# Compressed scores of a sparse attention: eight pieces behind the tiles of the query stage, or one block in front of the value projections

## The diff under test

`CompressedSoftmax.tensor` becomes `tensor_step`, which `nq` calls at the end of each of its steps. Step i of `nq` makes the eight matmuls of pair i-5, so that the pairs 0 to 7 stand behind the steps 5 to 12. The waits for the compressed keys and values stand in front of pair 0, the wait for the normalised pair in front of each pair. The number of matmuls, their operands, banks and semaphores stay. The code of VectorE, ScalarE, GpSimd and the DMA queues is the same, and so is their order.

```diff
--- before.py
+++ after.py
@@ -1582,28 +1582,32 @@
         self.p_ready = k.sem("compressed_probs")
         self.done = k.sem("compressed_scaled")
 
-    def tensor(self, pe):
-        k = self.k
-        self.waits(pe)
-        for half in range(2):
-
-            banks = self.ts[2 * half:2 * half + 2]
+    BEHIND = 5
+
+    def tensor_step(self, pe, step):
+
+        k, pair = self.k, step - self.BEHIND
+        if pair < 0:
+            return
+        half, j = pair // 4, pair % 4
+        banks = self.ts[2 * half:2 * half + 2]
+        if pair == 0:
+            self.waits(pe)
+        if j == 0:
             for t in banks:
                 k.open_aux(pe, t)
-            for j in range(4):
-                pair = 4 * half + j
-                self.wait_q(pe, pair)
-                g = pair // 2
-                slot = (g % 2) * 2 + g // 2
-                for i in range(NT):
-                    for e in range(2):
-                        at = (j * NT + i) * NCMP
-                        mm = pe.matmul(k.aux(banks[e])[:, at:at + NCMP],
-                                       self.q[e * HD:(e + 1) * HD, pair, i * P:(i + 1) * P],
-                                       self.keys[e * HD:(e + 1) * HD, slot * NCMP:(slot + 1) * NCMP],
-                                       start=True, stop=True)
-                        if j == 3 and i == NT - 1:
-                            mm.then_inc(k.aux_full, 1)
+        self.wait_q(pe, pair)
+        g = pair // 2
+        slot = (g % 2) * 2 + g // 2
+        for i in range(NT):
+            for e in range(2):
+                at = (j * NT + i) * NCMP
+                mm = pe.matmul(k.aux(banks[e])[:, at:at + NCMP],
+                               self.q[e * HD:(e + 1) * HD, pair, i * P:(i + 1) * P],
+                               self.keys[e * HD:(e + 1) * HD, slot * NCMP:(slot + 1) * NCMP],
+                               start=True, stop=True)
+                if j == 3 and i == NT - 1:
+                    mm.then_inc(k.aux_full, 1)
 
     def vector_step(self, dve, i):
         k, n = self.k, HQ * NT
@@ -1806,7 +1810,7 @@
         super().__init__(k, after)
         self.outs, self.src, self.raw, self.dst, self.gain, self.mean, self.span = outs, src, raw, dst, gain, mean, span
         self.mt, self.roots, self.ahead, self.beside = [], [], len(ahead.us) if ahead else 0, beside
-        self.filler, self.hosted = filler, None
+        self.filler, self.hosted, self.scores = filler, None, None
         if filler is not None:
             self.then = filler
         for i in range(outs + 1):
@@ -1848,6 +1852,8 @@
                 mm.then_inc(k.acc_full, 1)
             if self.beside is not None:
                 self.beside.tensor_step(pe, i)
+            if self.scores is not None:
+                self.scores.tensor_step(pe, i)
 
     def convert_second(self, eng, convert):
         if not self.ahead:
@@ -3875,7 +3881,7 @@
         cs = CompressedSoftmax(k, q2, keys, comp, gate, cmx, nq.wait_dst,
                                cmp_.wait_done, tb.wait_ready)
         pvs = SplitTokens(k, xs6, [wide_tokens(k, vs[b]) for b in range(2)], after=nq, lo_used="gate_input_lo_used")
-        pvs.beside = cs
+        nq.scores = pvs.beside = cs
         spread = Spread(k, pvs, kraw, kd, lambda e: (pvs.wait_lo_used(e), nq.wait_dst(e, DT_ + 3)))
         pairs = []
         for pair in range(DT_):
```

## The program it belongs to

```python
# q: 16 query heads of 64, RMS-normalised per head; k_cmp: 31 compressed keys for each of 4 key heads
s_c = jnp.einsum('bqghd,bngd->bgqhn', qb, k_cmp).astype(jnp.float32) * scale
s_c = s_c + group_bias(rel_table, t5_bucket(t[:, None] - cmp_end[None, :])[None, None])
p_c = masked_softmax(s_c, (cmp_end[None, :] <= t[:, None])[None, None, :, None, :])
o_c = jnp.einsum('bgqhn,bngd->bqghd', p_c.astype(v_cmp.dtype), v_cmp)
```

## Where the time went without the edit

| quantity | value |
|---|---|
| median of 3 runs | 2051.96 us |
| lowest and highest of them | 2047.59 and 2052.47 us |
| time of the profiled execution | 2050.15 us |
| span of its trace | 2048.3 us |
| mean granted TensorE clock | 0.992 of 2.4 GHz |

### Profiler output for the unedited kernel

One profiled execution on the slowest core, in us unless ns is written; L12 is line 12 of the kernel. 1 busy time (PEld: TensorE's weight loads), 2 busy tenths in 40 slices (PEclk: granted clock), 3 DMA queues, 4 the chain that ended last, 5 costly groups with the idle time before them and its releaser, 6 DMA issues.

```text
span 2048.3 us, 31662 instructions
## 1 busy us (share of the span) xinstructions
PE 1968.6 (96%) x13058; PEld 1528.3 (75%) x13058; DVE 1129.1 (55%) x1810; ACT 801.5 (39%) x1369; POOL 445.2 (22%) x536
## 2 busy tenths in 40 slices
PE   8989999999999988889999989999999999999999
PEld 6847888888767778756787854568888678888887
DVE  5354444444577757658356755544356456566422
ACT  4264332232546533243225366653254442232211
POOL 0551000000303566642000056622221010000000
PEclk9999999999999999999999999999999999999999
DMA  5203232222233210002374100032232222322222
GB/s 187 79 21 103 87 99 93 93 93 94 101 101 135 89 56 4 5 13 85 102 219 162 63 21 1 1 113 99 87 124 81 65 91 93 103 89 96 87 93 87
DMA packets 46733, 174.91 MB, mean 85 GB/s; under 512 B 5071, under 2 KB 5455, under 8 KB 45824
## 3 DMA queue, kind: packets, MB, share of 16 engines
q1 hardware_dynamic: 43488, 154.35, 22.8%
q0 software_dynamic: 3104, 18.56, 2.7%
HBM read 166.53 MB, written 10.55 MB: 86 GB/s over the span
## 4 chain that ended last, share of the span: by engine, by line
PE 87%; DVE 5%; ACT 3%; POOL 3%; issue 2%; DMA 0%; SPq 0%; DVEq 0%; POOLq 0%; ACTq 0%
PE ps L300 22%; PE ps L301 22%; PE ps L305 22%; PE ps L2701 3%; PE ps L1425 2%; PE ps L1012 2%; PE ps L2709 2%; PE ps L1409 2%; PE ps L1689 1%; ACT arena L1520 1%; PE ps L1378 1%; DVE arena L1481 1%; DVE arena L1465 1%; PE ps L1846 1%; PE ps L3403 1%
## 5 line engine op out<-in xcount | busy, mean ns | idle before, releaser
L280 ACT ACTIVATE w_hi<-wring 128x1024 fp32r<-128x1024 f32 (+1 forms) x267 | 280.1, 1049 | 580.1 <-PE ps L305 552.5
L286 DVE TENSOR_TENSOR w_lo<-wring,w_hi 128x1024 fp32r<-128x1024 f32 (+1 forms) x267 | 333.7, 1250 | 222.9 <-ACT w_hi L280 220.5
L300 PE MATMUL ps<-ffn_input_hi,w_hi 128*128 128x512 f32 x352 | 139.5, 396 | 0.0
L301 PE MATMUL ps<-ffn_input_hi,w_lo 128*128 128x512 f32 x352 | 139.1, 395 | 0.0
L1567 POOL TENSOR_TENSOR arena<-arena 128x512 f32<-128x512 f32 (+3 forms) x160 | 111.2, 719 | 32.2 <-DVE arena L1473 27.2
L300 PE MATMUL ps<-gate_input_hi,w_hi 128*128 128x512 f32 x256 | 107.2, 419 | 6.4 <-DVE w_lo L286 4.8
L301 PE MATMUL ps<-gate_input_hi,w_lo 128*128 128x512 f32 x256 | 102.1, 399 | 0.0
L300 PE MATMUL ps<-mlp_input_hi,w_hi 128*128 128x512 f32 x256 | 101.6, 397 | 0.0
L300 PE MATMUL ps<-mlp_hi,w_hi 128*128 128x512 f32 x256 | 101.2, 395 | 0.0
L301 PE MATMUL ps<-mlp_input_hi,w_lo 128*128 128x512 f32 x256 | 101.2, 395 | 0.0
L301 PE MATMUL ps<-mlp_hi,w_lo 128*128 128x512 f32 x256 | 101.2, 395 | 0.0
(11 more groups left out here) (482 smaller groups left out, 4561.2 us busy)
## 6 DMA issues: line engine op xcount, KB each, us to landing
wring<-weights SPq DMA_DIRECT2D x276, 512.0 KB, 3.5
bias_wide_scratch<-bias_line_scratch POOLq DMA_DIRECT2D x1, 4096.0 KB, 24.5
arena<-bias_wide_scratch POOLq DMA_DIRECT2D x1, 4096.0 KB, 18.0
wring<-weights SPq DMA_DIRECT2D x9, 384.0 KB, 3.0
arena<-x_t SPq DMA_DIRECT2D x4, 512.0 KB, 6.8
xn_scratch<-arena POOLq DMA_DIRECT2D x1, 2048.0 KB, 6.8
x_scratch<-arena POOLq DMA_DIRECT2D x1, 2048.0 KB, 8.1
arena<-xn_scratch POOLq DMA_DIRECT2D x1, 2048.0 KB, 8.8
```

Of the source, the lines that this page charges most:

```text
L280: act.activation(self.w_hi[:, m % SPLIT, 0:n], self.wring[:, g % RING, 0:n], ACT.Copy).then_inc(self.w_hi_ready, 1)
L286: dve.tensor_tensor(self.w_lo[:, m % SPLIT, 0:n], self.wring[:, g % RING, 0:n], self.w_hi[:, m % SPLIT, 0:n].bitcast(F32), ALU.subtract).t ...
L300: pe.matmul(out, hi[:, c, :], src.hi[:, at + c, :], start=(at + c == 0), stop=False)
L301: pe.matmul(out, lo[:, c, :], src.hi[:, at + c, :], start=False, stop=False)
```

## Timing with the edit

Run time stayed within half a per cent, up by 0.16%.

The changed kernel takes 2053.95 us in the median of 20 runs (2050.23 to 2057.43), the kernel before in as many runs 2051.99 us (2046.18 to 2054.91). The ratio is 1.0016, with a 95% interval of 1.0009 to 1.0024: slower by 3.3 us, between 1.8 and 4.9 (the two medians lie 2.0 us apart; this text goes by the ratio, which is formed from all the runs). That is inside the 0.3% treated as no change. The forecast was 2056.5, a loss of 4.5 us on the median of the first runs, 2051.96.

A forecast was written before the change was run, and what follows sets the result against it. TensorE, busy 96%, was taken to bound the kernel. Pieces and pair 0's wait delay VectorE's tail 8.8 us, so value projections end at 1190.7 instead of 1185.0: +5.7, 2057.7, given as 2056.5 us, range 2051 to 2061.

The forecast's parts named there:

- TensorE runs through: Value projections: conversions not late, TensorE never waits, end at 1184.9, no change, 2050 to 2052 us; chance 0.14.
- The wait in front of pair 0: Query stage, behind step 5's mean: TensorE waits 1.45 us for the compressed keys VectorE writes at 1112.7.
- A piece: Sixteen narrow records behind a query step: 0.90 us plus edge gaps, 1.26 us in all; bounds 0.90 and 1.6.
- The clock in the block: Granted clock would be 1.00 where the block stood; before, 2.9 us of the block ran at 1.2 GHz.
- the clock's rival: Clock falls in the value projections' new waits; behind the second it adds 1.7 us, +7.4, 2057.6 to 2059.4; chance 0.20.
- What is late next: Mean of tile 10 and VectorE's tail 8.8 us later; TensorE idles 2.2 and 2.9 us, value projections end at 1190.7.
- The total: Whole kernel: value projections end 5.7 us later and everything behind shifts, 2057.7 us on the median; number given 2056.5.
- what the block costs today: Block of 128 records before the value projections: 8.7 us; slow clock costs about 1.4 us there, 1.9 in value products.
- Only part of the delay appears: Query stage: no wait at pair 0 (+4.2) or pieces partly hidden (+2 to +3), 2052 to 2055 us; chance 0.10.
- Faster: Over 0.3% faster; even with free pieces and waits the tail allows only 3.1 us less; chance 0.04.

The follow-up runs named there:

- thin block: Kernel before, its block of 64 score matmuls cut to the 4 that signal its banks: 2045.04 us, ratio 0.9974.
- orders: Changed kernel, value unit 1 converted in step 11, ScalarE's drains and VectorE's conversions moved ahead of exponential, shift and scaling: 2052.00 us, ratio 1.0009.
- after: The changed kernel itself, pairs 0 to 7 behind steps 5 to 12, against the kernel before: 2053.95 us, ratio 1.0016.
- unit 1 early: Changed kernel with value unit 1 converted on both engines in step 11 of the query stage: 2053.90 us, ratio 1.0016 against the kernel before.
- behind six: Changed kernel with each pair one step later, pairs 6 and 7 both behind step 12: 2052.55 us, ratio 1.0007 against the kernel before.

## Looking back

### Why the prediction was right, and what it missed

That the time came out within 0.3% says little by itself, since the rival "TensorE runs through" would have given that too. The profile is what bears out the mechanism. By its own steps:
- **The wait in front of pair 0.** Forecast 1.45 us; the mean ends at 1110.52 + 0.86 and the piece starts at 1112.80, 1.42 later, released by VectorE's last step for the keys. Right.
- **A piece.** Forecast 1.26, measured 1.22. Sixteen records at the 0.056 us between two starts are 0.90 us, so the gaps at its edges are there and take 0.32. Right.
- **The clock in the block.** No fall there any more. Right. But the clock's rival was put at the wrong place. It named the waits of the value projections; there a fall came too (both profiles of the changed kernel), and it was hidden by the wait for the drain, as the forecast had said of a fall behind the first wait. The one that cost something, 1.6 us, came in the first profile behind the wait of pair 0, which the rival had not considered.
- **What is late next.** Forecast: low part of unit 1 at 1170.05, wait 2.2; drain 2.9; high part of unit 3, 0.5 by its figures; end at 1190.7. The profile has the low part at 1171.5, 1169.9 without the 1.6 of the clock; the wait is 2.2; the drain's is 1.1, because the fall in unit 1's products used up 1.7 of it; the wait for the high part is 0.2; the end of the products is at 1192.2, 1190.6 without the clock. The second profile has the stretch at +5.6 against the sum of +5.7. The mechanism and its sizes are right, and the thin block shows that it is this tail that binds.
- **The total.** The time is +3.3 us, not +5.7 nor the +4.5 of the number given. The step that was off is the first one, "what the block costs today": it took 1.4 and 1.9 us as the price of the slow clock from one execution, and the sum starts from that execution's end of 1185.0, which holds this price. Three profiles have 3.4, 5.1 and 6.8 us in the stretch, so the block removed was worth about 1.7 us more on average than in the sum. The text had allowed for this when it went from 2057.7 to 2056.5, but with too little. The mean of three profiles against two gives +4.7, which is within the timed interval of 1.8 to 4.9. If the other 1.4 us are more than noise, they lie outside the stretch. At the end of the attention, near 1335 to 1345, the clock was at half for 6.8, 3.4 and 6.8 us in the three profiles of the kernel before and for none in the two of the changed kernel. The timed executions agree: the mean granted clock is 0.9908 in 35 of the kernel before and 0.9933 in the 20 of the changed one, which over the span is an estimated 38 and 28 us at half clock, 10 us less. In the stretch the profiles have only 5.1 us less (10.2 against 5.1), so about half of it lies elsewhere and would be worth some 2.5 us where TensorE sets the end. The changed kernel is thus helped by a slow clock that comes less often; why it does outside the stretch stays open.
- **The rival "TensorE runs through"** fell: it waits, and where it does not (both orders changed) the attention waits instead. **"Only part of the delay appears"** describes the measured sum by its size, but not by its reason: all of the delay is there, against a kernel before that is a little slower than its profile. **"Faster"** was bounded at -3.1 us by the tail; the thin block came to -3.0 in the stretch.

The rule of the Trainium skill ("TensorEngine Tiling (Array Packing)", Key Properties) that a change of tiling mode drains TensorE agrees with 1.22 us for a piece whose records take 0.90; the rule on weight loads pulled ahead ("TensorE: Matmul & The Clock Gate", Step-by-step) would have left a stretch of about +3.7 instead of the +5.6 measured. The timed +3.3 is near that +3.7 by accident: the 1.22 us of a piece rules it out.

### What to carry to other kernels

A block that an engine works off may be the cover for another engine's tail: before it is cut or moved, look at when the other engines finish what they began ahead of it. Small work is best put behind the instruction that starts the other engine's longest chain, not ahead of it: here the kernel is 3.3 us slower with six of the eight pieces and a wait ahead of the mean of tile 10, and 4.1 us faster with all of them behind it. The second figure is mostly clock that was not lost; both lie inside the 0.3% that is treated as no change. And where the clock falls in a stretch, one profile is one draw: its loss there should be taken from several.

### What was not expected of the hardware

- The same block of 128 narrow records took 8.75 us in one execution and 11.19 in another, with half clock for 6.8 to 13.7 us in and behind it. Half of that time at half clock accounts for the spread of the stretch, 3.2 us, to within 0.2 us.
- Split in two groups with one wide mean between them, the same records ran at full clock (3.76 us each); the fall came only behind them, in the one profile that there is of this kernel.
- A wait of 1.3 to 1.4 us with 16 narrow records behind it was followed by a fall in two profiles ("after" at 1114.6, "orders" at 1117.9) and not in two others (the second of "after", "unit 1 early"); of the five profiles with waits of over 2 us in the value projections four had a fall behind one of them, and "behind six" (waits of 1.3 and 2.7 us) had none.
- A fall of the clock behind a wait cost nothing where a later wait followed: the 3.4 us behind the wait for unit 1 leave the 33.4 us from the mean of tile 10 as they are in "behind six", which had no fall.
